# Attention probabilities normalised in place and transposed, in place of a product with the diagonal of the row inverses

**Profile.** The page is one execution under the profiler, slowest core; times in us unless marked ns, Lnnn a source line. Parts: engine busy times, 40 slices in busy tenths (PEclk is TensorE's granted clock), DMA queues, the critical chain, the costliest instruction groups (busy, mean ns, idle before and its releaser), DMA issues.

```text
span 950.8 us, 18521 instructions
## 1 busy us (share of the span) xinstructions
PE 901.1 (95%) x6689; PEld 849.4 (89%) x6689; DVE 604.5 (64%) x1182; ACT 347.4 (37%) x619; POOL 238.3 (25%) x278
## 2 busy tenths in 40 slices
PE   5999999998799999998989899999999999999997
PEld 5899999987577878776689899999999999999997
DVE  4378634686789888887534487777787777322221
ACT  5341455364343444442423433333333332112111
POOL 4000232462333231231012133333333333201000
PEclk8999999999899999997999999999999999999999
DMA  8333323321000000100002233333322232233321
GB/s 250 81 84 78 95 77 82 84 76 35 15 15 2 14 14 14 47 0 1 1 26 86 67 89 89 88 88 88 88 83 76 84 88 83 84 95 108 102 62 36
DMA packets 114629, 63.53 MB, mean 67 GB/s; under 512 B 7836, under 2 KB 113054, under 8 KB 114588
## 3 DMA queue, kind: packets, MB, share of 16 engines
q1 hardware_dynamic: 112396, 59.17, 22.3%
q0 software_dynamic: 2192, 3.81, 1.6%
HBM read 59.85 MB, written 2.70 MB: 66 GB/s over the span
## 4 chain that ended last, share of the span: by engine, by line
PE 86%; DVE 6%; issue 4%; ACT 2%; POOL 1%; SPq 1%; DMA 0%; DVEq 0%; ACTq 0%; POOLq 0%
PE PS L1141 62%; PE PS L1354 4%; PE PS L1338 4%; PE PS L1319 3%; PE PS L1176 3%; PE PS L1265 2%; PE PS L1308 2%; PE PS L1214 2%; PE PS L1261 1%; PE PS L1292 1%; PE PS L1362 1%; PE PS L1283 1%; DVE small L1010 1%; DMA vrows<-in_state_ffn_conv_dram 0%; PE PS L1325 0%
## 5 line engine op out<-in xcount | busy, mean ns | idle before, releaser
L541 ACT ACTIVATE w_hi<-w_raw 128x1024 fp32r<-128x1024 f32 (+2 forms) x104 | 107.6, 1035 | 373.0 <-PE PS L1141 358.6
L773 DVE TENSOR_TENSOR w_lo<-w_raw,w_hi 128x1024 fp32r<-128x1024 f32 (+2 forms) x104 | 127.3, 1224 | 123.8 <-ACT w_hi L541 123.5
L1141 PE MATMUL PS<-x2h,w_hi 128*128 128x274 f32 x704 | 148.3, 292 | 2.9 <-DVE x2l L1077 2.9
L1141 PE MATMUL PS<-x2l,w_hi 128*128 128x274 f32 x704 | 147.6, 291 | 0.0
L1141 PE MATMUL PS<-x2h,w_lo 128*128 128x274 f32 x704 | 147.5, 291 | 0.0
L1141 PEld LDWEIGHTS PS<-x2h,w_hi 128*128 128x128 f32 x704 | 112.4, 190 | 3.2 <-issue 3.1
L1141 PEld LDWEIGHTS PS<-x2l,w_hi 128*128 128x128 f32 x704 | 112.8, 190 | 0.0
L1141 PEld LDWEIGHTS PS<-x2h,w_lo 128*128 128x128 f32 x704 | 112.0, 190 | 0.0
L1141 PE MATMUL PS<-xnh,w_hi 128*128 128x274 f32 x384 | 83.1, 298 | 4.4 <-DVE w_lo L773 2.3
L1141 PE MATMUL PS<-xnl,w_hi 128*128 128x274 f32 x384 | 81.9, 295 | 0.0
L1141 PE MATMUL PS<-xnh,w_lo 128*128 128x274 f32 x384 | 81.1, 293 | 0.0
(11 more groups left out here) (254 smaller groups left out, 1707.1 us busy)
## 6 DMA issues: line engine op xcount, KB each, us to landing
w_raw<-in_w_up_dram SPq DMA_DIRECT2D x44, 512.0 KB, 3.8
w_raw<-in_w_in_dram SPq DMA_DIRECT2D x24, 512.0 KB, 3.8
w_raw<-in_w_down_dram SPq DMA_DIRECT2D x16, 512.0 KB, 3.7
w_raw<-in_w_out_dram SPq DMA_DIRECT2D x8, 512.0 KB, 3.9
w_raw<-in_w_down_dram SPq DMA_DIRECT2D x8, 384.0 KB, 4.0
xnat<-in_x_prompt_dram SPq DMA_DIRECT2D x4, 512.0 KB, 5.3
w_raw<-in_w_in_dram SPq DMA_DIRECT2D x4, 416.0 KB, 5.6
wq<-in_w_q_b_dram SPq DMA_DIRECT2D x8, 192.0 KB, 2.5
```

What stands on the lines that cost most here:

```text
L541: nc.scalar.activation(hi[:, slot % 2, 0:n], raw[:, slot % 4, 0:n], ACT.Copy).then_inc(s_hi, 1)
L773: tt(lo[:, slot % 2, 0:n], raw[:, slot % 4, 0:n], hi[:, slot % 2, 0:n].bitcast(F32), ALU.subtract).then_inc(s_lo, 1)
L1141: last = mm(PS[:, 2 * rank + j, 0:HT], w[:, slot % 2, cols], x[:, k0 + k, j * HT:(j + 1) * HT], start=(k0 + k == 0 and first), stop=(k0 + ...
```

**Old kernel.**

- median of 3 runs: 953.52 us (949.57 to 953.8)
- span of the profiled execution: 950.8 us
- PE busy: 901.1 us (95%)
- PEld busy: 849.4 us (89%)
- DVE busy: 604.5 us (64%)
- ACT busy: 347.4 us (37%)
- POOL busy: 238.3 us (25%)
- mean granted TensorE clock: 0.980

**Task.**

```
scale = QK_DIM ** -0.5
s = (jnp.einsum('bqhd,bkhd->bhqk', qn, k_nope, preferred_element_type=jnp.float32)
     + jnp.einsum('bqhr,bkr->bhqk', qr, k_rope, preferred_element_type=jnp.float32))
visible = k_chunk[None, :] <= (qp // CHUNK)[:, None]
s = jnp.where(visible[None, None], s * scale, -jnp.inf)
p = jax.nn.softmax(s, axis=-1).astype(v.dtype)
return jnp.einsum('bhqk,bkhd->bqhd', p, v)
```

**Modification.** VectorE no longer makes a diagonal matrix. It multiplies the exponentials of a step by the row inverses in place, over all of the step's columns (128 to 512; for the sample step 256 on all partitions and 32 more on the first 64). TensorE turns the blocks with `nc.tensor.transpose` against the identity.

```
-        dg = at("diag", [P, 3, P], rs_at)
...
-                ts(dg[:, n % 3, :], ident[:, :], sm[:, 1:2], None, ALU.mult).then_inc(s_dg, 1)
+                w = width(n) if n < 8 else HP
+                last = ts(Pn[:, n % 3, 0:w], Pn[:, n % 3, 0:w], sm[:, 1:2], None, ALU.mult)
+                if n == 8:
+                    last = ts(Pn[0:R2, 2, HP:HP + DEC], Pn[0:R2, 2, HP:HP + DEC], sm[0:R2, 1:2], None, ALU.mult)
+                last.then_inc(s_dg, 1)
...
                 for a in range(n % 4 + 1 if n < 8 else 2):
-                    last = mm(bank[:, a * P:(a + 1) * P], Pn[:, n % 3, a * P:(a + 1) * P], dg[:, n % 3, :], start=True, stop=True)
+                    last = nc.tensor.transpose(bank[:, a * P:(a + 1) * P], Pn[:, n % 3, a * P:(a + 1) * P], ident[:, :])
                 if n == 8:
 
                     R2 = 2 * DEC
-                    last = mm(bank[:, 2 * P:2 * P + R2], Pn[0:R2, 2, HP + DEC - P:HP + DEC], dg[0:R2, 2, 0:R2], start=True, stop=True)
+                    last = nc.tensor.transpose(bank[:, 2 * P:2 * P + R2], Pn[0:R2, 2, HP + DEC - P:HP + DEC], ident[0:R2, 0:R2])
```

More of the change, by code:

```diff
@@ L265, in layer @@
         s_tr, s_trf = sem("kq_transposed"), sem("kq_columns")
-        s_s, s_mx, s_e, s_dg = sem("scores"), sem("score_max"), sem("exps"), sem("row_inverse")
+        s_s, s_mx, s_e, s_dg = sem("scores"), sem("score_max"), sem("exps"), sem("probs_normed")
         s_pt, s_ptf = sem("probs_transposed"), sem("probs_columns")
```

**Effect.** New time over old: 1.0107, so slower.

The changed kernel takes 961.83 us (median of four runs, 958.76 to 963.23), beside 952.43 us for the kernel before in four runs on the same chip: ratio 1.0107, 95% interval 1.0086 to 1.0128. It is slower by 1.1%. The profiled execution, the fastest of the four, has a span of 956.8 us, 6.0 more than the one of before.

The account below looks back on a forecast made before the run. VectorE was taken to pace the first six pairs (+3.5 us) and TensorE the last two (-4 us), with TensorE's saved 20 us mostly becoming idle time. The sum of -0.5 us gave 953.0 us, range 943 to 962.

Parts of the forecast that it names:

- the one for the pair's end: End of each of the first six pairs: the last transposes shorten VectorE's wait by 0.5 us.
- a falling clock: Idle TensorE may be granted a lower clock, as after its wait at 428 to 436 us; part of the 961 us case.
- a scaling twice as dear: Scaling at 1.04 ns a column adds 2 us a pair: 961 us with lower clock; slower by over 0.5%: chance 0.27.
- VectorE paces the pair: First six pairs: VectorE's order sets the pace, so each pair gains +0.6 us, +3.5 us in all.
- What a transpose saves: Attention pairs: one record of 0.11 us replaces a product's two; 23 products, 2.5 us a pair, 20 us of TensorE work.
- What the scaling costs: VectorE's scaling of 128 to 512 columns in place of 128: 0.5 ns a column, 1.1 us more a pair.
- The last two pairs: Last two pairs of attention: less VectorE work and a chain on TensorE, so -2 us each, -4 us.

**Why the prediction missed: the end of each pair lost the clock.**

**The main cause.** The change made the kernel slower, 1.0107 of the time before, because in each of the first six head pairs TensorE now stands idle for 1.87 us ahead of the sample step, in place of 1.05 us, and behind that stretch its granted clock falls from 1.00 to 0.50 (from 2.4 to 1.2 GHz). The work that runs at the half clock, the values and projections at the pair's end, is what VectorE waits for before it can go on to the next pair. With nothing changed but that the idle stretch was filled with unneeded work, six products or twelve transposes, the clock stayed at 1.00 at the end of all six pairs, a pair took 29.83 us in place of 31.37, and the kernel 951.4 or 951.0 us: 1.0006 (0.9992 to 1.0020) and 0.9996 (0.9984 to 1.0008) of the time before. The whole measured loss of about 1.1% goes away with it.

**The step that failed** is the one for the pair's end. The prediction said that the shorter transposes of the sample step would cut VectorE's wait there by 0.5 us, from the 4.7 us between the last row inverse and the sample output. With the idle stretch filled that is what happens, 4.2 us. In the changed kernel it takes 5.8 us, 1.1 more than before. The term was forecast at -0.5 us a pair and came out at +1.1, over six pairs a miss of about 10 us in a sum of -0.5. The prediction named a falling clock, but only tied to a scaling twice as dear, and its sum left it out. The kernel before already had such a fall, in its seventh pair, the first with less VectorE work, behind 1.75 us of idle TensorE (the wait, then the clock, 0.50, in a window behind it):

```profile
431.49 0.77 PE L1338 MATMUL PS<-diag,Pn 128*128 128x128 f32 x4 [1.75 <-DVE diag L1014]
```

```profile
432.00:436.00 4.00, 1.60 (x6) 0.80 (x5) 3.70 (x12) 0.73 (x2) 0.00 (x0) 0.50 0.00 0
```

The six stretches of 1.05 us were short of that by 0.7 us, and the change added 0.8 to each. A scaling twice as dear was not needed: making TensorE faster and what it waits for later both lengthen the same gap. With all columns scaled in place but turned by products as before, the gap was 1.41 us and the clock fell in five of six pairs (965.4 us); with transposes but only 128 columns of each step scaled, it was 1.66 us and the clock fell in five of six (951.3 us); with both, the change itself, it was 1.87 us and it fell in six of six; before the change, at 1.05 us, in none of the six.

**VectorE paces the pair: right.** It was read from a VectorE that waits for TensorE only at the pair's end. With the transposes in and VectorE's work kept about as it was (128 columns scaled), a pair at a full clock took 28.83 us in place of 29.3: of 2.5 us taken from TensorE, half a microsecond arrives. With the full scaling and the idle stretch filled a pair took 29.83 us, 0.5 more than before, where 0.6 was forecast.

**What a transpose saves: right.** A product of two records gave way to one record; a pair has 186 records after and 211 before, about the 23 expected (a few records are missing from traces). At 0.11 us a record that is 2.5 us a pair, most of it off the path.

**What the scaling costs: right in size, in part by luck.** 0.5 ns a column was estimated, and 0.52 ns measured. But the two rows named for it, 285 ns for 128 columns and 447 ns for a cast of 548, make 0.39 ns a column between them, so the working does not give the figure. The scalings were forecast at 1.1 us more a pair; VectorE's busy time in a pair is 0.99 us higher with full than with narrow scaling (26.69 and 25.70). Against the kernel before it rose by 1.31 us (25.48 to 26.79), mostly since a 64x1 addition, which ends with a GpSimd operation that runs beside it, took 1.48 us in place of 1.12: it starts earlier, as the wait for ScalarE ahead of it is gone (0.39 us before), and ends with that operation as before, so by these times it adds nothing to the pair. In both kernels this addition stands just ahead of the sample step's scaling and so inside the wait of TensorE that lost the clock; no run took it away. At a full clock the width costs 4.9 us in all, the difference between full and narrow scaling with the idle stretch filled in both.

**The last two pairs: the path right, the size in part luck.** There VectorE has less to do and most of the chain ran over TensorE: -4 us were forecast, and from the sixth pair's output to the end of attention it went from 52.8 to 48.2 us, -4.6. But the kernel with the six products, which has nothing different from the changed one in these two pairs, took 49.9 us there, -2.9. The clock is the difference: in the changed kernel the half clock was shorter there, with a mean of 0.93 and not 0.90 as in the two others (before, changed, changed with the products):

```profile
428.07:480.88 52.81, 44.45 (x301) 33.62 (x299) 34.16 (x106) 18.75 (x57) 3.88 (x12) 0.90 0.00 1
```

```profile
439.73:487.96 48.23, 37.53 (x255) 25.41 (x254) 36.04 (x108) 19.18 (x58) 4.09 (x12) 0.93 0.00 1
```

```profile
429.97:479.88 49.91, 38.80 (x255) 26.66 (x254) 36.14 (x108) 19.18 (x58) 4.14 (x12) 0.90 0.00 1
```

So the forecast of 953 us, no change, is nearly what the kernel does once its clock is held up at the pairs' ends. In some of the six pairs the half clock lasted longer than in the others (the 4.5 us ahead of the sample output had a mean clock of 0.57 in one pair and 0.71 in two); what decides that was not tested. With equal idle stretches of 1.41 us the clock fell in one pair and held in the next, so the length of the stretch makes a fall likely but does not settle it; that stays open as well.

**What to carry to other kernels.**

Taking work off TensorE where another engine sets the pace lengthens TensorE's waits, and a wait that grew from one to nearly two microseconds cost the full clock here for what comes behind it; look whether that work is on the path, as it is at the end of a pair here. So price a change that speeds TensorE up or delays what it waits for by the longest idle stretch it will leave, and read the granted clock behind the longest such stretch of the kernel before. Where the gap cannot be closed with useful work, unneeded products or transposes in it can pay: 1.3 us of them in each of six pairs gave back about 10 us here, the whole loss, but no more than that.

**What the runs showed of the hardware.**

- Ahead of the sample step of the first six pairs, a stretch of 1.41, 1.66 or 1.87 us without TensorE work was followed by a granted clock of 0.50 for some 3 us or more in 5, 5 and 6 of six pairs; a stretch of 1.05 us, or the 0.3 to 0.6 us left behind a filling, never was.
- The length alone does not tell. A wait of 1.47 us early in the first pair was followed by a full clock in the changed kernel and by 0.50 in the one with the six products, and a wait of 2.57 or 2.58 us at the end of attention, which all seven kernels have, by 0.50 in two of them and by 1.00 in five.
- Transposes held the granted clock at 1.00 as well as products: 29.83 us a pair with either in the idle stretch. The Trainium skill, "TensorE: Matmul & The Clock Gate", "Part 4: PE-mode transpose", says that the full rate of the gate does not engage for transpose mode; these runs show the clock kept up at the end of all six pairs through a filling of transposes alone, with products ahead of it, and the measurement decides for this case.
- A 64x1 addition on VectorE took 1.48 us where the same form right behind it took 0.15, and it ended with the GpSimd operation that ran meanwhile (335.88 + 1.48 = 337.36 us, against 335.56 + 1.79 = 337.35). The Trainium skill, "SBUF — State Buffer", "SBUF: two separate sides", speaks of a port pair that VectorE and GpSimd take in turn for whole instructions, also for a VectorE operation with two inputs in SBUF; the trace agrees with these two end times. POOL is GpSimd:

```profile
335.56 1.79 POOL L465 TENSOR_TENSOR kqs<-Qn 128x960 f32<-128x960 f32 x1 [6.40 <-DVE small L948]
335.71 0.15 DVE L1008 COPY small<-small 64x1 f32<-64x1 f32 x1
335.80 0.37 ACT L665 ACTIVATE Pn<-PS,small 128x128 f32<-128x128 f32 x1
335.88 1.48 DVE L1009 TENSOR_TENSOR small<-small 64x1 f32<-64x1 f32 x1
...
337.40 0.15 DVE L1010 TENSOR_TENSOR small<-small 64x1 f32<-64x1 f32 x1
```
